# Compressed keys as weights, the first two weight tiles side by side, and one weight halved earlier

## What was changed

At the start, the first gate and up tile are run abreast: each input chunk is multiplied with both. The second weight is loaded behind the second chunk and halved behind the second chunk's scaling; the squares follow after all scalings, and VectorE adds them in place of GpSimd. In each layer, a step that halves the weight three ahead is put in front of the two latents' factors and scalings. The compressed scores of all 512 tokens are computed once per layer, with 32 keys as weights and 512 queries streaming, into two banks, copied to a tile by ScalarE and VectorE; each group of 128 queries then transposes its part of it twice. One gate product (`opened[13]`) moves from before the first score to before this step.

```diff
-    def dense4(self, names, xs):
+    def abreast(self, names, xs):
...
+        w = len(names)
+        us = [self.unit(name, m, 0, K, ahead=w - 1 - k) for k, (name, m) in enumerate(names)]
+        order = [(c, k) for c in range(KC - 2) for k in range(w)] + [(c, k) for k in range(w) for c in (KC - 2, KC - 1)]
...
-            if c == 0:
-                self.step("stream", load_to=-1, split_to=0, on=("act", "dve"))
-            self.acc_tok, r = self.square_in(self.xT[:, c, :], c == 0, xt[c])
+            if c < 2:
+                self.step("stream", load_to=-1, split_to=c, on=("act", "dve"))
+        for c in range(KC):
+            self.acc_tok, r = self.square_in(self.xT[:, c, :], c == 0, xt[c], on="dve")
         self.factor()
...
-        xs = self.ffn("f1", ht, hook=self.rope_tables())
+        xs = self.ffn("f1", ht, hook=self.rope_tables(), wide=1)
...
             def last():
+                self.stream(3)
                 second()
...
         OB.give(b, kc_t)
+        opened[13]()
+        cross = tile([128, 2, T], RA + 48 * K)
+        got = [OB.take() for g in range(2)]
...
+        crossing((2, 3, 0), False)
         for g in range(2):
...
         tmp.give(i3, (n, "pe"))
+        n = crossing((1,), True)
...
-        opened[13]()
         first_scores()
         opened[14]()
...
+        elif kind == "cmp_cross":
+            e.wait_ge(*s["bts"], s["kc_t"])
+            for h in s["hs"]:
+                e.wait_ge(s["qt_"][h])
+                for g in range(2):
+                    ins = pe.matmul(s["banks"][g][32 * h:32 * h + 32, :], s["kcm"][64 * g:64 * g + 64, 32 * g:32 * g + 32],
+                                    s["qq"][64 * g:64 * g + 64, h, :], start=True, stop=True)
...
         elif kind == "cmp_score":
-            e.wait_ge(s["bt"], s["kc_t"])
-            qt = s["qt"]
-            for h in range(8):
-                p0 = 64 * (h // 4)
-                e.wait_ge(s["qt_"][h % 4])
-                if h == 4:
-                    e.wait_ge((n, "half"))
-                ins = pe.matmul(s["bank"][:, h * 32:h * 32 + 32], s["qq"][p0:p0 + 64, h % 4, qt * 128:(qt + 1) * 128],
-                                s["kcm"][p0:p0 + 64, (h // 4) * 32:(h // 4) * 32 + 32], start=True, stop=True)
...
+            e.wait_ge(s["bt"], s["t"], P.c_tok)
+            for g in range(2):
+                ins = pe.transpose(s["bank"][:, g * 128:(g + 1) * 128], s["cross"][:, g, s["qt"] * 128:(s["qt"] + 1) * 128],
+                                   P.cn("ident"))
             e.then_inc(ins, "scores", (n, "pe"))
...
+        elif kind == "cmp_cross":
+            if s["last"]:
+                e.wait_ge((n, "pe", 0))
+                e.then_inc(act.copy(s["dst"][:, 0, :], s["banks"][0][:]), "acts", (n, "a"))
...
+        elif kind == "cmp_cross":
+            if s["last"]:
+                e.wait_ge((n, "pe", 1))
+                vec(dve.tensor_copy(s["dst"][:, 1, :], s["banks"][1][:]), (n, "d"))
...
-                if c in (0, 4):
-                    weights(c // 4)
+                if c < 2:
+                    weights(c)
```

More of the change, by code:

```diff
@@ L272, in dense @@
         return b, bank, (n, "pe")
-    def dense4(self, names, xs):
+    def abreast(self, names, xs):
         got = [self.OB.take() for _ in names]
[L276 to L279, removed]
+        w = len(names)
+        us = [self.unit(name, m, 0, K, ahead=w - 1 - k) for k, (name, m) in enumerate(names)]
+        order = [(c, k) for c in range(KC - 2) for k in range(w)] + [(c, k) for k in range(w) for c in (KC - 2, KC - 1)]
+        n = self.step("abreast", banks=[g[1] for g in got], bts=[g[2] for g in got], us=us, order=order,
+                      xs=[xs(c) for c in range(KC)], load_to=us[-1][0] + 4, split_to=us[-1][0] + 2)
         self.stage()
@@ L461, in postnorm, with ffn @@
         return new, ht
-    def ffn(self, name, ht, hook=None, wide=False):
+    def ffn(self, name, ht, hook=None, wide=0):
         free = self.now()
@@ L484, in ffn @@
         if wide:
-            r = self.dense4([(name + "_g", 0), (name + "_u", 0), (name + "_g", 1), (name + "_u", 1)], self.hs(ht))
-            j0 = 2
+            r = self.abreast([(name + "_" + s, j) for j in range(wide) for s in "gu"], self.hs(ht))
+            j0 = wide
         for j in range(j0, FC):
@@ L490, in ffn @@
             works = [(j, self.PB, *two)]
-            if j == 2 and j0:
-                works += [(k, self.OB, *r[2 * k], *r[2 * k + 1]) for k in range(2)]
+            if j == j0 and wide:
+                works += [(k, self.OB, *r[2 * k], *r[2 * k + 1]) for k in range(wide)]
             gate_up(works, free + self.rope_done if hook is not None and j == 13 else free)
@@ L715, in by_columns @@
             return a.rearrange("p (r t c) -> p t r c", r=8, t=4)
-        for m, r in enumerate(self.dense4([("qka", m) for m in range(4)], H)):
+        for m, r in enumerate(self.abreast([("qka", m) for m in range(4)], H)):
             qt_.append(self.evacuate(OB, *r, qa[:, m, :].rearrange("p (t r c) -> p t r c", t=4, r=8), fr, view=by_columns))
@@ L883, in go @@
         xt, ht = self.postnorm(lambda c: self.gn[:, 3, c:c + 1], ft, xt, 4, product, store)
-        xs = self.ffn("f2", ht, wide=True)
+        xs = self.ffn("f2", ht, wide=2)
         free = self.now()
@@ L1090, in layer @@
         if L == 0:
-            for m, r in enumerate(self.dense4([("clat" + s_, m) for m in range(4)], H)):
+            for m, r in enumerate(self.abreast([("clat" + s_, m) for m in range(4)], H)):
                 ct.append(self.evacuate(OB, *r, cf[:, m, :], fr))
@@ L1337, in layer, with crossing @@
         OB.give(b, kc_t)
+        opened[13]()
+        cross = tile([128, 2, T], RA + 48 * K)
+        got = [OB.take() for g in range(2)]
+        def crossing(hs, last):
+            return self.step("cmp_cross", banks=[g[1] for g in got], bts=[g[2] for g in got], qq=qq, qt_=list(qt_), kcm=kcm,
+                             kc_t=kc_t, dst=cross, hs=hs, last=last)
+        crossing((2, 3, 0), False)
         for g in range(2):
@@ L1343, in layer @@
         tmp.give(i3, (n, "pe"))
+        n = crossing((1,), True)
+        cross_t = [(n, "a"), (n, "d")]
+        for g in range(2):
+            OB.give(got[g][0], cross_t[g])
         sg = tile([128, 4, 24], RA + 45 * K)
@@ L1362, in cmp_scores @@
                         i, S, f = tmp.take()
-                        n = self.step("cmp_score", qt=qt, bank=bank, bt=bt, qq=qq, qt_=qt_, kcm=kcm, kc_t=kc_t, S=S, f=f,
-                                      sgs=sgs, sgt=sgt)
+                        n = self.step("cmp_score", qt=qt, bank=bank, bt=bt, cross=cross, t=cross_t, S=S, f=f, sgs=sgs, sgt=sgt)
                         OB.give(b, (n, "b"))
@@ L1575, in tensor @@
                         e.then_inc(ins, "sums", ("used", u), (n, "pe"))
-        elif kind == "dense4":
+        elif kind == "abreast":
             for c, k in s["order"]:
@@ L1689, in tensor @@
             e.then_inc(ins, "stats", (n, "pe"))
-        elif kind == "cmp_score":
-            e.wait_ge(s["bt"], s["kc_t"])
-            qt = s["qt"]
-            for h in range(8):
-                p0 = 64 * (h // 4)
-                e.wait_ge(s["qt_"][h % 4])
-                if h == 4:
-                    e.wait_ge((n, "half"))
-                ins = pe.matmul(s["bank"][:, h * 32:h * 32 + 32], s["qq"][p0:p0 + 64, h % 4, qt * 128:(qt + 1) * 128],
-                                s["kcm"][p0:p0 + 64, (h // 4) * 32:(h // 4) * 32 + 32], start=True, stop=True)
-                if h == 3:
-                    e.then_inc(ins, "scores", (n, "half"))
+        elif kind == "cmp_cross":
[5 more added lines that the diff above has]
+                                    s["qq"][64 * g:64 * g + 64, h, :], start=True, stop=True)
+                    if s["last"] and h == s["hs"][-1]:
+                        e.then_inc(ins, "scores", (n, "pe", g))
+        elif kind == "cmp_score":
+            e.wait_ge(s["bt"], s["t"], P.c_tok)
+            for g in range(2):
+                ins = pe.transpose(s["bank"][:, g * 128:(g + 1) * 128], s["cross"][:, g, s["qt"] * 128:(s["qt"] + 1) * 128],
+                                   P.cn("ident"))
             e.then_inc(ins, "scores", (n, "pe"))
@@ L1734, in scalar @@
             e.here((n, "act"))
-        elif kind in ("dense", "dense4", "squeeze"):
+        elif kind in ("dense", "abreast", "squeeze"):
             halves(s)
@@ L1869, in vector @@
                 vec(dve.tensor_scalar(P.gh[:, i, :], P.gn[:, j, :], 0.5, None, ALU.mult), P.gh_tok)
-        elif kind in ("dense", "dense4", "squeeze", "tokens"):
+        elif kind in ("dense", "abreast", "squeeze", "tokens"):
             rests(s)
```

## The program it belongs to

```python
def _swiglu(x, w_gate, w_up, w_down):
    return (jax.nn.silu(x @ w_gate) * (x @ w_up)) @ w_down
...
        s = jnp.einsum('bqgrd,bngd->bgrqn', qc, k_cmp).astype(jnp.float32) * scale
        p_cmp = masked_softmax(s, cmp_end[None, :] <= tq[:, None])
        o_cmp = jnp.einsum('bgrqn,bngd->bqgrd', p_cmp.astype(dt), v_cmp)
...
    q = (rmsnorm(cq, q_norm) @ w_q_up).reshape(B, S, C_HEADS, C_NOPE + C_ROPE)
    kv = (rmsnorm(ckv, kv_norm) @ w_kv_up).reshape(B, S, C_HEADS, C_NOPE + C_V)
```

## Baseline

| | |
|---|---|
| time, median of 3 runs | 3154.7 us (3150.68 to 3158.47) |
| the profiled execution | 3156.41 us, span 3154.6 us |
| TensorE matmul busy | 3072.7 us (97%) |
| TensorE weight load busy | 2503.7 us (79%, beside the matmuls) |
| VectorE busy | 1702.3 us (54%) |
| ScalarE busy | 1200.2 us (38%) |
| GpSimd busy | 296.9 us (9%) |
| mean DMA rate | 108 GB/s |

### Its profile

The page is one execution under the profiler, slowest core; times in us unless marked ns, Lnnn a source line. Parts: engine busy times, 40 slices in busy tenths (PEclk is TensorE's granted clock), DMA queues, the critical chain, the costliest instruction groups (busy, mean ns, idle before and its releaser), DMA issues.

```text
span 3154.6 us, 40545 instructions
## 1 busy us (share of the span) xinstructions
PE 3072.7 (97%) x15420; PEld 2503.7 (79%) x15420; DVE 1702.3 (54%) x3061; ACT 1200.2 (38%) x2229; POOL 296.9 (9%) x351
## 2 busy tenths in 40 slices
PE   8999999999999999999999999999999999999998
PEld 6888877778788888777768888888877767888886
DVE  6653354446655327655657555436656666555434
ACT  3322334343432233644543332224545453322222
POOL 2000110001100002011001100013111001100002
PEclk9999999999999999999999999999999999999999
DMA  5323473225233333235115323334224315332332
GB/s 157 120 94 112 112 154 124 77 92 176 91 99 104 108 100 102 69 101 158 63 58 181 99 94 101 97 113 132 91 90 123 111 41 164 110 104 97 96 98 94
DMA packets 107569, 339.65 MB, mean 108 GB/s; under 512 B 16608, under 2 KB 17136, under 8 KB 107248
## 3 DMA queue, kind: packets, MB, share of 16 engines
q1 hardware_dynamic: 86384, 273.90, 27.3%
q0 software_dynamic: 20992, 63.15, 6.7%
HBM read 300.55 MB, written 27.52 MB: 104 GB/s over the span
## 4 chain that ended last, share of the span: by engine, by line
PE 51%; ACT 4%; DVE 3%; issue 2%; DMA 1%; POOL 0%; SPq 0%; POOLq 0%; DVEq 0%; ACTq 0%
PE bk L1557 15%; PE bk L1559 15%; PE bk L1558 15%; ACT t L1780 2%; PE bk L1647 2%; PE bk L1625 2%; PE bk L1633 1%; ACT t L1788 1%; DVE t L1854 1%; ACT t L1774 0%; SPq L2199 0%; PE bk L1698 0%; DMA t<-t 0%; ACT t L1728 0%; DVE t L1927 0%
## 5 line engine op out<-in xcount | busy, mean ns | idle before, releaser
L1557 PE MATMUL bk<-t,t 128*128 128x512 f32 x3808 | 1492.2, 392 | 20.9 <-DVE t L1854 12.5
L1559 PE MATMUL bk<-t,t 128*128 128x512 f32 x3808 | 1479.5, 389 | 0.0
L1558 PE MATMUL bk<-t,t 128*128 128x512 f32 x3808 | 1479.3, 388 | 0.0
L1557 PEld LDWEIGHTS bk<-t,t 128*128 128x128 f32 x3808 | 717.8, 189 | 184.3 <-issue 28.1
L1854 DVE TENSOR_TENSOR t<-t,t 128x1024 fp32r<-128x1024 f32 (+3 forms) x540 | 618.3, 1163 | 405.8 <-ACT t L1728 405.3
L1559 PEld LDWEIGHTS bk<-t,t 128*128 128x128 f32 x3808 | 718.0, 189 | 148.6
L1558 PEld LDWEIGHTS bk<-t,t 128*128 128x128 f32 x3808 | 718.1, 189 | 144.6 <-issue 1.0
L1728 ACT CAST t<-t 128x1024 fp32r<-128x1024 f32 (+3 forms) x540 | 513.7, 980 | 226.0 <-PE bk L1559 112.8
L1780 ACT ACTIVATE t<-t,t 128x256 f32<-128x256 f32 (+3 forms) x336 | 173.2, 517 | 137.7 <-DVE t L1927 136.9
L2157 POOL TENSOR_TENSOR t<-t,t 128x512 f32<-128x512 f32 x65 | 89.0, 1370 | 1407.3 <-ACT t L1758 1406.5
L1771 ACT CAST t<-t 128x512 fp32r<-128x512 f32 x88 | 54.6, 621 | 436.7 <-DVE t L1914 436.7
(11 more groups left out here) (165 smaller groups left out, 2013.7 us busy)
## 6 DMA issues: line engine op xcount, KB each, us to landing
t<-in_f_g SPq DMA_DIRECT2D x88, 512.0 KB, 4.3
t<-in_f_u SPq DMA_DIRECT2D x88, 512.0 KB, 3.5
t<-in_f_d SPq DMA_DIRECT2D x64, 512.0 KB, 4.3
t<-in_gate SPq DMA_DIRECT2D x48, 512.0 KB, 3.7
gate_scratch<-t POOLq DMA_DIRECT2D x64, 256.0 KB, 2.3
t<-gate_scratch POOLq DMA_DIRECT2D x64, 256.0 KB, 4.0
t<-in_f_d SPq DMA_DIRECT2D x32, 384.0 KB, 3.1
t<-in_wo SPq DMA_DIRECT2D x24, 512.0 KB, 3.8
```

Source lines behind the costliest of these rows:

```text
L1557: pe.matmul(o, wh, xh, start=start, stop=False)
L1558: pe.matmul(o, wh, xl, start=False, stop=False)
L1559: return pe.matmul(o, wl, xh, start=False, stop=stop)
```

## Measured

About level: a run takes 0.47% less time than it did.

The kernel after takes 3139.57 us (median of five runs, 3135.38 to 3142.23) against 3156.03 us before in the same comparison: 16.5 us less by the medians. The ratio is 0.9953, which is 14.8 us, with a 95% interval of 0.9942 to 0.9964 (11 to 18 us). Against all 25 runs of before that were taken together with the first four experiments (median 3154.31 us) it is 14.7 us less. The profiled execution took 3139.57 us, its span 3137.8 us.

A forecast was written before the change was run, and what follows sets the result against it. The prediction took TensorE, busy 97% of the span, to bound the kernel. Start 3.5, latents 4.5 and scores 6 us sum to 14 us less, giving 3141 us, between 3130 and 3152.

The forecast's parts named there:

- TensorE bounds the kernel: Whole kernel: TensorE is busy 97% of the span, so savings count only where they shorten its work or waits.
- Start, 3.5 us: First gate and up tiles: both would end at 24 instead of 27.46 us, so 3.5 us less.
- the waits for chunks: First gate tile: TensorE's waits of about 0.75 us for input chunks arriving 1.7 us apart should close.
- six matmuls answer each chunk: Start: each input chunk would feed six matmuls instead of three, with the squares coming later.
- Latents, 4.5 us: Last values' weight in both layers: halved earlier, its wait for the low half goes, 4.5 us less together.
- The next weight: Latents: the weight after the last values' weight would queue behind the same VectorE scalings; counted within the 4.5 us.
- the 3.72 us: Latents, layer 0: the last values' weight waits 3.72 us for its low half, a wait that would go.
- Scores, 6 us: Compressed scores: 17.4 us of score steps become 13.5 us; 4 us less, 9 if all half pace goes, 6 taken.
- The matmuls of the new way: Compressed scores: sixteen 512-column matmuls, in pairs on two halves of the rows, about 1.0 us a pair, 8 us.
- The transposes: Compressed scores: sixteen transposes at 0.44 us a pair, 3.5 us.
- the copies: Compressed scores: two waits of TensorE for copies, about 1 us each.
- Half pace: Dense matmuls behind three score steps run at 0.63 us, not 0.39 us, losing about 1.8 us each, 5.4 us.

The follow-up runs named there:

- the first four experiments: Before with only new scores (3147.78 us), only new start (3148.83 us), only earlier latents halving (3148.63 us); after with one tile at a time (3139.58 us).

## Review

### Why the prediction was right

It forecast 3141 us, 14 us less, as 3.5 us from the start, 4.5 us from the latents and 6 us from the compressed scores; the measured time is 3139.57 us, 16.5 us less (14.7 us against the larger set of runs of before). The sum was right, one of its terms was right by errors that cancel, and one reason was wrong.

The main cause is that TensorE, the engine that bounds the kernel, does less and waits less in three stages whose savings add up: the compressed scores give 7.0 us (2.7 in layer 0, 4.3 in layer 1), the latents 4.7 us and the start 3.2 us, 14.9 us together. These are differences between the means of all profiles with the old and with the new code of a stage; for the scores the kernel that runs their pairs one after the other is left out. Behind the figures lie slow stretches as well: a few us in which the granted clock is 0.50 and a dense matmul starts every 0.43 us and not every 0.23 us.

TensorE bounds the kernel: right. It was busy 97% of the span before and after, and what the stages won reached the end. With the scores alone changed the kernel took 6.5 us less, with the start alone 5.5 us less, with the latents alone 5.7 us less (medians); each has an interval of about 6 us, and their sum of 17.7 us agrees with the whole within that.

Start, 3.5 us: right in size (3.2 us by the means, 2.9 us without the one profile that has a slow stretch there), and the waits for chunks closed. The prediction gave as a reason that six matmuls answer each chunk, the squares behind the scalings and the additions away from GpSimd. The first of these does nothing here: with one tile taken after the other and all else as in the change, the kernel took 3139.58 us, and the two tiles ended 0.17 us later. What remains is that VectorE's scalings came 0.68 us apart instead of 1.63 us. That GpSimd's additions beside them had stretched them is supported by the kernel before itself, where the first scaling took 0.75 us with GpSimd idle, but it was not run by itself; nor was the move of the squares, which took ScalarE 0.62 us per chunk between its own scalings of 0.71 us.

Latents, 4.5 us: right in size. With the weight halved earlier the wait in layer 0 is gone and none took its place; the stage is 3.6 us shorter by the means. In layer 1 it is 1.1 us shorter by the means, and 1.5 us where the same number of slow stretches falls into both. The next weight, which the prediction feared would queue behind the same scalings, made TensorE wait nowhere in that stage. But the 3.72 us that the prediction entered is the longest of four: the other profiles with the old order show 1.23, 2.19 and 2.20 us. In all four the last weight begins 38.2 to 38.7 us after one and the same dense matmul ahead of the latents, whether no, one or two slow stretches lie ahead of it, so the wait for VectorE hid them. With the new order it begins after 34.3, 35.9 and 37.3 us with none, one and two. The move is thus worth 3.9 us there without a slow stretch ahead and 1.4 us with two. In three of the four profiles with the old order a slow stretch also begins within 0.7 us of the end of this wait, in none with the new order; that it goes with the wait is likely, not shown.

Scores, 6 us: the sum was right, its terms were not. Counted from start to start, the eight old score steps took 16.4 us; the 17.4 us of the prediction held 1.0 us of waits besides. The matmuls of the new way were priced at 8 us and took 4.1 us: the prediction knew that a pair runs on two halves of the rows, but not that three pairs, with 32 columns of weights each, also run side by side. When each pair had to wait for the one before, three pairs took 3.30 us instead of 1.00 us. The transposes were priced at 3.5 us and took 1.5 us (eight times 0.19 us), since the next matmul starts behind them early. Together TensorE's own work fell by 10.7 us. But about 5 us of stage time are left of it where no slow stretch disturbs either side (about 153.0 to 150.8 us in layer 0, 168.2 to 165.3 us in layer 1; one more profile of the new way has 166.8 us there). The rest is given back, most of it in two places. First the copies: 1.99 and 1.18 us of waiting, where the prediction had 2 us together. ScalarE in layer 0 of the kernel after, and then TensorE:

```profile
1498.26 1.70 ACT L1852 COPY t<-bk 32x64 f32<-32x64 f32 x8
1499.98 0.58 ACT L1845 COPY t<-bk 128x512 f32<-128x512 f32 x1
```

```profile
1500.62 0.44 PE L1715 MATMUL bk<-t,t 128*128 128x128 f32 x2 [1.99 <-ACT t L1845]
```

The copy of the scores (L1845) stands behind eight small copies of 1.70 us. Second VectorE in the attention behind it, which the prediction did not have. TensorE's waits in some 40 us of layer 1 around the first score steps, in the kernel after and then in the kernel with the latents alone changed, which has the old score steps (engine, line, who ended the wait: us in total, times, longest):

```profile
PE bk L1715 <- ACT t L1845: 1.2, 1, 1.2
PE bk L1660 <- ACT t L1803: 1.1, 1, 1.1
PE bk L1646 <- DVE t L1946: 0.9, 1, 0.9
PE bk L1638 <- DVE t L1946: 0.7, 1, 0.7
PE bk L1638 <- DVE t L2152: 0.5, 1, 0.5
```

```profile
PE bk L1649 <- ACT t L1790: 1.0, 1, 1.0
PE bk L1627 <- DVE t L1929: 0.7, 1, 0.7
PE bk L1700 <- DVE t L2066: 0.6, 1, 0.6
```

The transposes of the probabilities (L1646) and the next scores (L1638) now wait 0.9 and 0.5 us for VectorE, in each layer. VectorE has the same softmax to do; by these waits the old score step of 2 us on TensorE had hidden it. Against these nearly 6 us of new waits some older ones went, such as that of the old score step itself (L1700). Over both scores' stages, between the same two profiles, TensorE is idle 4.2 us longer, and the products behind the new waits hold it some 1.5 us longer.

Half pace: the prediction counted three slow stretches behind score steps, 5.4 us, and reckoned with about a third of them going. Its trace holds four, and one costs about 1.6 us. A second profile of the same kernel had three in the scores' stages, with the start alone changed there was one, with the latents alone changed none: two per execution on average, some 3 us. With the new scores one was found in four profiles. That adds about 2 us (7.0 less 5.0) to what the work left. Four profiles on each side are few; that the old score steps draw slow stretches is likely by 8 against 1, and how often they do in the long run stays open. So the new matmuls and transposes were priced 5.9 us too high, and the waits behind VectorE and the longer products were priced at nothing; that these errors nearly cancel is luck.

### What to carry to other kernels

When a small matmul on the bounding engine is made cheaper, price the wait that it hid: of 10.7 us less work on TensorE, about half came back, mainly as waits for ScalarE's copies and VectorE's softmax. Small weights that leave rows and columns of the array idle can share one round (here three pairs in 1.00 us), so look whether such products can be issued side by side before pricing them one by one. And before a wait or a slow stretch in a trace is entered as a saving, look at a second profile of the same kernel: the wait of 3.72 us was 1.23 us in the next one.

### What was not expected of the hardware

Six 512-column products with 64 rows and 32 columns of weights (twelve instructions) took 1.00 us together, and 3.30 us when they went pair by pair. The Trainium skill, page "TensorE: Matmul & The Clock Gate", section "Part 3: Packing small matmuls — row/col tiling", says that small-M matmuls with outputs on different groups of 32 partitions run at the same time, and gives 2.38 times for three of them. This trace agrees that they overlap; the factor here is 3.3 for three groups, the waits of the chain included.

In the scores' stages the granted clock falls to 0.50 right behind some 2 us of matmuls with 32 columns, with no wait of TensorE over 0.8 us in the 5 us ahead, and not in every execution (behind 8 of 32 such steps). In the latents' stages it falls within 5.1 us of the start of 32 products of one column, in 14 of 16 places (two layers, eight profiles). The Trainium skill, same page, section "What's actually happening", says that the number of slow matmuls at a kernel's start varies between runs. The two profiles of before show the same in the middle of the kernel: four slow stretches in the scores' stages in one and three in the other, only one of them behind the same step.

VectorE's scalings of 128x512 came 1.63 us apart while GpSimd added squares and 0.68 us apart where GpSimd was idle; within the kernel before, one took 0.75 us before GpSimd began. No run here separates this from the other moves at the start.
